# Merge gates of a head-pair loop: seven half-size block products per gate strip in place of direct products

### Which function is being tuned?

```
u = RMSNorm(x)                                   # 288 x 2048
gates = sigmoid(u @ w_in[:, gate columns])       # three gates of 2048 columns each
o_a = RWKV-7 time mixing (16 heads of 64, a recurrence over the tokens)   # 288 x 1024
o_b = sparse attention, o_m = attention into a memory                     # 288 x 1024 each
mixed = gates[0] * (o_a @ p_a) + gates[1] * (o_b @ p_b) + gates[2] * (o_m @ p_m)
h = x + mixed @ w_o
```

### Which lines change?

Each gate strip is now a two by two block product after Strassen's pattern, as the w_o strips were before: seven products of 8 chunks and 144 tokens each, in place of two tiles of 16 chunks and 288 tokens. The sums of token blocks are formed once on VectorE (three in the unused buffer FORM, one over a quarter of `uT` itself); GpSimd forms four sums of weight blocks for each of the 24 gate strips; ScalarE copies products 1, 2 and 4 out of the banks, VectorE adds products 3, 5, 6 and 7, and one tanh over both tiles of a strip follows where there was one for each tile. A filler step is now half a gate product (4 chunks, 144 tokens) or a quarter of a p_b or p_m product (2 chunks, 288 tokens): 58 steps a pair where there were 32, placed 10 ahead of the gram products, 4 behind them, 1 and 3 at each level, 1 and 1 in each round, 2 between rounds and behind the last one, 3 behind the mean, and the 5 left behind the variance. The load of the state and the wait for the stored state move.

```diff
+        def factors(r, tokens):
+
+            b11, b12, b21, b22 = quarters(r % RING)
+            lo, hi = tokens[:, 0:8, :], tokens[:, 8:16, :]
+            return ((b11, lo[:, :, LO]), (b22, FS4), (b21, hi[:, :, LO]), (b12, lo[:, :, HI]), (b22, FS1), (b11, FS2), (b21, hi[:, :, HI]))
...
+        FIRST = {"gb": 0, "pb": 7, "gm": 9, "pm": 16, "ga": 18}
+        PER_PAIR = 25
+        GATE = {"gb": 0, "gm": 1, "ga": 2}
+        ST_WO = 3 * PAIRS
+
...
+            def weight_sums(n, r):
+
+                b11, b12, b21, b22 = quarters(r % RING)
+                pool.wait_ge(*slot_full(r))
+                nc.gpsimd.tensor_tensor(b12, b22, b12, ALU.subtract).then_inc(s("st_pool"), 1)
+                pool.drain()
+                pool.wait_ge(s("st_mm"), 7 * n + 1)
+                nc.gpsimd.tensor_tensor(b11, b12, b11, ALU.add).then_inc(s("st_pool"), 1)
+                pool.drain()
+                pool.wait_ge(s("st_mm"), 7 * n + 2)
+                nc.gpsimd.tensor_tensor(b22, b22, b11, ALU.subtract).then_inc(s("st_pool"), 1)
+                pool.wait_ge(s("st_mm"), 7 * n + 3)
+                nc.gpsimd.tensor_tensor(b21, b11, b21, ALU.subtract).then_inc(s("st_pool"), 1)
...
-                pair_in(j + 1)
+            for j in range(PAIRS):
+                weight_sums(3 * j, R_PAIR + 4 * j)
+                if j + 1 < PAIRS:
+                    pair_in(j + 1)
+                weight_sums(3 * j + 1, R_PAIR + 4 * j + 2)
+                if j + 1 < PAIRS:
+                    state_in(j + 1)
+                weight_sums(3 * j + 2, R_PAIR + 4 * j + 3)
                 pair_out(j)
...
+                todo = [(part, x, h) for part, count in PARTS for x in range(count) for h in range(2 if count == 7 else 4)]
...
+                def gate_half(part, x, h):
+
+                    n, r = 3 * j + GATE[part], R_PAIR + 4 * j + (0 if part == "gb" else GATE[part] + 1)
+                    if h == 0:
+                        gate_waits(part, x, n, r)
+                    w, tokens = factors(r, uT)[x]
+                    for c in range(4 * h, 4 * h + 4):
+                        ins = mm(merge_bank(j, part, x)[:, 0:HT], w[:, c, :], tokens[:, c, :], start=c == 0 and x < 6, stop=c == 7,
+                                 skip_group_check=x == 6)
+                    if h == 1:
+                        ins.then_inc(s("st_mm"), 1)
+
+                def gate_waits(part, x, n, r):
+
+                    if x == 0:
+                        pe.wait_ge(*slot_full(r))
+                    if x < 2:
+                        if part == "gb" and j:
+                            pe.wait_ge(s("st_dve"), 4 * n - 1 + x)
+                        elif part == "gb" and x:
+                            pe.wait_ge(s("u_forms"), 1)
+                        elif part != "gb":
+                            pe.wait_ge(s("mg_prod"), primed(4 * j + (1 if part == "gm" else 3) + x))
+                    elif x == 2:
+                        pe.wait_ge(s("st_act"), 3 * n + 1)
+                    elif x == 3:
+                        pe.wait_ge(s("st_act"), 3 * n + 2)
+                        pe.wait_ge(s("st_pool"), 4 * n + 1)
+                    elif x == 4:
+                        pe.wait_ge(s("st_dve"), 4 * n + 1)
+                        pe.wait_ge(s("st_pool"), 4 * n + 3)
+                    elif x == 5:
+                        pe.wait_ge(s("st_act"), 3 * n + 3)
+                    else:
+                        pe.wait_ge(s("st_dve"), 4 * n + 2)
+                        pe.wait_ge(s("st_pool"), 4 * n + 4)
+
+                def plain_quarter(part, x, h):
+
+                    k0, z0, g = (0, Z_Q, 0) if part == "pb" else (8, Z_MQ, 1)
+                    if h == 0:
+                        pe.wait_ge(*slot_full(R_PAIR + 4 * j + 1))
+                        pe.wait_ge(s("st_dve"), 4 * (3 * j + g) + 3 + x)
+                    wv = rslot[(R_PAIR + 4 * j + 1) % RING]
+                    for c in range(2 * h, 2 * h + 2):
+                        ins = mm(merge_bank(j, part, x), wv[:, k0 + c, P * x:P * x + P], Z[:, z0 + c, :], start=c == 0, stop=c == 7)
+                    if h == 3:
                         ins.then_inc(s("mg_mm"), 1)
-
-                def unit_waits(u, q):
...
-                merge_mms(5)
+                merge_mms(10)
...
-                merge_mms(2)
+                merge_mms(4)
...
-                    merge_mms(1)
+                    merge_mms(3)
...
+                    if r < NR - 1:
+                        merge_mms(2)
                 ins.then_inc(s("rw_y"), 1)
-                merge_mms(1)
+                merge_mms(2)
...
-                merge_mms(1)
+                merge_mms(3)
                 pe.wait_ge(s("rw_dev"), j + 1)
                 mm(bank[3][:, 0:T], blk, t1, start=True, stop=True)
                 mm(bank[4][:, 0:T], blk, kk, start=True, stop=True).then_inc(s("rw_var"), 1)
                 merge_mms(len(todo))
...
-                        act.wait_ge(s("mg_prod"), primed(4 * j + (0 if kind == "gb" else 1 + t)))
-                    A(dst, bank[u % 2][:, 0:T], ACT.Tanh, scale=0.5).then_inc(s("mg_exp"), 1)
+                def product_out(part, x):
+
+                    n = 3 * j + GATE[part]
+                    left, right = gate_tiles(j, part)
+                    act.wait_ge(s("st_mm"), 7 * n + x + 1)
+                    if part == "gm" and x < 2:
+                        act.wait_ge(s("mg_prod"), primed(4 * j + 1 + x))
+                    elif part == "gb" and x == 0:
+                        act.wait_ge(s("mg_prod"), primed(4 * j))
+                    dst = {0: left[:, HI], 1: right[:, LO], 3: right[:, HI]}[x]
+                    A(dst, merge_bank(j, part, x)[:, 0:HT], ACT.Copy).then_inc(s("st_act"), 1)
+
+                def gate(part):
+
+                    both = Z[:, Z_K + j:Z_V + j + 1:Z_V - Z_K, :] if part == "ga" else mgs
+                    act.wait_ge(s("st_dve"), 4 * (3 * j + GATE[part]) + 4)
+                    A(both, both, ACT.Tanh, scale=0.5).then_inc(s("mg_exp"), 1)
...
+                product_out("gb", 0)
+                product_out("gb", 1)
...
+                product_out("gb", 3)
+                gate("gb")
+                for x in (0, 1, 3):
+                    product_out("gm", x)
+                gate("gm")
+                for x in (0, 1, 3):
...
 
                 act.wait_ge(s("rw_var"), j + 1)
                 A(t2, bank[3][:, 0:T], ACT.Sqrt, scale=1.0 / HD_A, bias=vec["eps"][:, 0:1]).then_inc(s("rw_std"), 1)
-                gate(9)
+                gate("ga")
...
+                return ap.unsqueeze(1).to_broadcast([P, 2, HT])
+
+
+            def third_out(n, b, left, scale):
+
+                dve.wait_ge(s("st_mm"), 7 * n + 3)
+                dve.wait_ge(s("st_act"), 3 * n + 1)
+                V.scalar_tensor_tensor(left[:, LO], b[:, 0:HT], scale, left[:, HI], ALU.mult, ALU.add).then_inc(s("st_dve"), 1)
+
+            def fifth_out(n, b, right, scale):
+
+                r2 = right.rearrange("p (a t) -> p a t", a=2)
+                dve.wait_ge(s("st_mm"), 7 * n + 5)
+                dve.wait_ge(s("st_act"), 3 * n + 3)
+                V.scalar_tensor_tensor(r2, twice(b[:, 0:HT]), scale, r2, ALU.mult, ALU.add).then_inc(s("st_dve"), 1)
+
+            def sixth_out(n, b, left, right, scale):
+
+                r2 = right.rearrange("p (a t) -> p a t", a=2)
+                dve.wait_ge(s("st_mm"), 7 * n + 6)
+                V.scalar_tensor_tensor(left[:, HI], b[:, 0:HT], scale, left[:, HI], ALU.mult, ALU.add).then_inc(s("st_dve"), 1)
+                dr()
+                V.tensor_tensor(r2, r2, twice(left[:, HI]), ALU.add)
+
+            def seventh_out(n, b, left, right, scale):
+
+                dr()
+                dve.wait_ge(s("st_mm"), 7 * n + 7)
+                V.scalar_tensor_tensor(left[:, HI], b[:, 0:HT], -scale, right[:, HI], ALU.mult, ALU.add).then_inc(s("st_dve"), 1)
+                dr()
+
             def mix(t, tile, rows=P):
...
                     n += 1
             mixes(1)
 
...
             V.memset(kn, 1.0)
+            V.tensor_tensor(FS1, u21, u22, ALU.add)
             mixes(4)
...
             dve.wait_ge(s("kn_mm"), PAIRS)
...
+            V.tensor_tensor(FS4, u12, FS2, ALU.subtract)
...
             mixes(4 * U_ALL)
+            V.tensor_tensor(u21, u11, u21, ALU.subtract).then_inc(s("u_forms"), 1)
...
                 dr()
+                gate_out("gb", 2)
                 dve.wait_ge(s("rw_exp"), j + 1)
...
                 dve.sem_inc(s("rw_hat"), 1)
+                gate_out("gb", 4)
...
+                gate_out("gb", 5)
...
+                        gate_out("gb", 6)
...
+                        merge("pb", 0)
                     elif l == 2:
-                        merge(3)
+                        merge("pb", 1)
...
+                        gate_out("gm", 2)
                 dve.sem_inc(s("rw_s0"), 1)
+                gate_out("gm", 4)
...
-                        merge(5)
-                    elif r == 3:
...
```

(182 more changed lines are left out.)

15 lines of the change are left out of this document (1 added, 14 removed).

### What did one profiled run look like?

How to read it: one execution, slowest core, us unless ns; L and a number is a source line. 1 busy time by engine, 2 the same in 40 slices (tenths; PEclk the granted TensorE clock), 3 DMA queues, 4 the chain that set the end, 5 groups by cost and what they waited for, 6 DMA issues and landing times.

```text
span 2071.3 us, 27544 instructions
## 1 busy us (share of the span) xinstructions
PE 1999.1 (97%) x11565; PEld 1362.7 (66%) x11565; DVE 631.2 (30%) x1689; ACT 262.4 (13%) x643; POOL 138.7 (7%) x151
## 2 busy tenths in 40 slices
PE   8999999999999999999999999999995999899997
PEld 6767888777777777777777777778883333333332
DVE  3063222212222443534435345333113222121212
ACT  2221111122111010110101101000111000000002
POOL 0010000000000000000000000013550000000000
PEclk9999999999999999999999999999997999999999
DMA  9563433443235142341433413376435999999997
GB/s 303 106 185 122 135 122 122 162 134 111 85 123 158 50 127 90 120 126 43 127 101 110 127 43 124 117 248 215 144 136 205 429 427 426 428 428 426 429 422 277
DMA packets 196703, 404.51 MB, mean 195 GB/s; under 512 B 11648, under 2 KB 166112, under 8 KB 181472
## 3 DMA queue, kind: packets, MB, share of 16 engines
q1 hardware_dynamic: 187616, 379.50, 50.3%
q0 software_dynamic: 6304, 19.14, 3.4%
q10 hardware_dynamic: 2656, 4.06, 0.6%
HBM read 392.01 MB, written 10.67 MB: 194 GB/s over the span
## 4 chain that ended last, share of the span: by engine, by line
PE 88%; DMA 8%; DVE 1%; issue 1%; SPq 1%; DVEq 0%; another core or an unknown queue 0%; ACT 0%; ACTq 0%
PE bank L815 20%; PE bank L1021 19%; PE bank L1023 7%; PE bank L1172 6%; PE bank L1281 6%; PE bank L812 5%; PE bank L1314 3%; DMA Z<-in_w 3%; PE bank L1131 3%; DMA SC<-in_w 3%; PE bank L1331 2%; DMA ring<-in_w 2%; PE bank L1264 2%; PE bank L1072 1%; PE bank L1066 1%; PE bank L779 1%
## 5 line engine op out<-in xcount | busy, mean ns | idle before, releaser
L815 PE MATMUL bank<-uT,ring 128*128 128x288 f32 x1696 | 428.1, 408 | 0.5 <-DVE uT L1770 0.5
L1021 PE MATMUL bank<-uT,ring 128*128 128x288 f32 x1536 | 406.4, 414 | 0.0
L815 PEld LDWEIGHTS bank<-uT,ring 128*128 128x128 f32 x1696 | 317.1, 190 | 88.7 <-issue 6.2
L1021 PEld LDWEIGHTS bank<-uT,ring 128*128 128x128 f32 x1536 | 282.6, 190 | 79.0 <-issue 3.1
L1023 PE MATMUL bank<-Z,ring 128*128 128x288 f32 x512 | 140.5, 417 | 0.0
L812 PE MATMUL bank<-ring,Z 128*128 128x256 f32 x512 | 117.4, 382 | 0.0
L1023 PEld LDWEIGHTS bank<-Z,ring 128*128 128x128 f32 x512 | 92.6, 189 | 25.6 <-issue 1.4
L812 PEld LDWEIGHTS bank<-ring,Z 128*128 128x128 f32 x512 | 95.4, 190 | 16.1 <-issue 2.3
L1281 PE MATMUL bank<-ring,Z 128*64 128x512 f32 x256 | 91.4, 623 | 8.3 <-issue 8.3
L1281 PE MATMUL bank<-Z 128*64 128x512 f32 x256 | 90.2, 618 | 4.4 <-issue 4.4
L1606 ACT ACTIVATE Z<-bank 128x288 f32<-128x288 f32 x48 | 19.7, 411 | 584.0 <-PE bank L1021 584.0
(11 more groups left out here) (437 smaller groups left out, 2187.9 us busy)
## 6 DMA issues: line engine op xcount, KB each, us to landing
ring<-in_w_in SPq DMA_DIRECT2D x102, 1024.0 KB, 7.8
Z<-in_w SPq DMA_DIRECT2D x31, 2048.0 KB, 30.2
ring<-in_w SPq DMA_DIRECT2D x30, 2048.0 KB, 30.6
SC<-in_w SPq DMA_DIRECT2D x21, 2048.0 KB, 29.1
FORM<-in_w SPq DMA_DIRECT2D x10, 2048.0 KB, 34.1
ring<-in_w_mem_kv SPq DMA_DIRECT2D x16, 1024.0 KB, 6.6
ring<-in_w_o SPq DMA_DIRECT2D x16, 1024.0 KB, 6.7
ring<-in_p_b SPq DMA_DIRECT2D x8, 1024.0 KB, 10.5
```

The source lines that it names most:

```text
L815: ins = mm(b[:, 0:T], wv[:, c, P * t:P * t + P], uT[:, c, :], start=c == 0, stop=c == KC - 1)
L1021: ins = mm(b[:, 0:T], wv[:, c, P * t:P * t + P], uT[:, c, :], start=c == 0, stop=c == last - 1)
```

### What were the times without the change?

| | |
|---|---|
| Median of three runs | 2073.68 us (2071.14 to 2074.35) |
| The profiled execution | 2073.1 us, span 2071.3 us |
| PE busy | 1999.1 us (97%) |
| VectorE, ScalarE, GpSimd busy | 631.2, 262.4, 138.7 us |
| Mean granted TensorE clock | 0.985 |

### What happened to the run time?

New time over old: 1.0262, so slower.

The changed kernel takes 2127.12 us (median of three runs, 2126.96 to 2128.37) against 2073.68 before: a ratio of 1.0262, 95% interval 1.0247 to 1.0276. It is 53 us slower, where 2039 us was forecast.

What follows compares the result with a forecast made beforehand. TensorE, never still in the head-pair loop, was taken as the bound: 42 us gained, less 3 behind the last pair, 1 to 2 for token forms and 4 for VectorE, leaves about 34: 2039 us, range 2027 to 2059.

Steps and rivals of the forecast that it cites:

- the term for VectorE: Over all head pairs: twelve more small VectorE operations a pair and some level waits missed by tenths, an estimated 4 us.
- its sums come in time for TensorE: Gate products: a GpSimd sum takes 2.35 us, two lie between products one and five; products two to four, 5.8 us, cover them.
- The rival: VectorE's longer chain, slowed beside GpSimd, comes late; TensorE waits over 5 us in each pair: about 2078 us; slower, chance 0.08.
- The gain on TensorE: Loop over head pairs: cheaper gate products, less the added costs, leave about 34 us of gain.
- the price of the w_o stage: Gate products at that stage's 136 ns a record: 2688 records take 366 us in place of 406, 40 us less.
- the sum took 42: Gate products at half of 242 ns gain 47 us, less 5 us for three more filler visits in each of eight pairs.
- the five half steps behind the variance: Filler of 4.85 us beside VectorE's 4.4 us; the next pair covers later take-outs, behind the last pair an estimated 3 us.

### Why was the prediction wrong?

**Main cause.** GpSimd's sums of weight blocks hold up VectorE. At the start of each pair three sums of a gate strip and the first of the next strip fall on the chain by which VectorE makes the operands of the recurrence's gram products. Four operations on it, with both inputs in SBUF or copying and scaling within SBUF, are held until a sum ends: from 0.82, 0.49, 0.33 and 0.43 us before they went to 2.83, 2.42, 2.31 and 3.91 in one pair. With the sums left out and every signal kept (the gates are then not the reference's), the changed kernel took 2041.3 us in place of 2127.1, so they cost 86 us and turn a gain of 31 us into a loss of 53. Four such sums a pair that nobody used, three of them at the pair's start, put into the kernel before, took it from 2072.2 to 2126.6 us.

**How the 86 us reach the end.** By the profiles of the changed kernel with and without sums, TensorE's wait for VectorE in front of the fifth of the pair's first seven block products makes up 61.3 us (eight times, 7.7 on the mean), and its busy time 24.6 us (1988.4 against 1963.8): behind the standstill the granted clock is 0.50, 1.2 of 2.4 GHz, and 16 records of that product take 4.21 us where 16 of an earlier one took 2.12 at 1.00. The Trainium skill ("TensorE: Matmul & The Clock Gate", What's actually happening) gives 1.2 GHz for an idle TensorE and 2.4 GHz for a busy one; this trace agrees, with the clock at 0.50 behind 8 us of idling and at 1.00 in the busy rest of the pair.

**The step that failed** is the term for VectorE: its twelve added operations a pair (fifteen, by the counts after) and waits missed by tenths in the levels were to cost an estimated 4 us over all pairs. In its place the sums' hold on VectorE cost 86 us. The term priced VectorE by rows taken while GpSimd was idle, and asked of GpSimd only whether its sums come in time for TensorE. They do: 2.35 us each was right (2.38 measured), and the wait was not for them. What VectorE does while they run has no price in the sum; it stood only among the ways to be wrong. The rows could have raised the question, though not answered it: in the w_o stage, where GpSimd formed such sums before the change, VectorE's sum of two tiles in SBUF took 0.458 us, and from 1460 to 1482 us it fell where no sum ran. An operation measured beside an idle engine has no price beside a busy one.

**Which operations are held.** The Trainium skill ("SBUF — State Buffer", Who interferes with whom) says that VectorE and GpSimd share a pair of SBUF ports by a lock that is held for a whole instruction, and that VectorE wants it for an operation with two SBUF inputs or in a two-port mode. This case agrees on both points: the held operations have two SBUF inputs or are the copy and the scaling, which the section lists among those that can enter such a mode; beside a sum an operation with one input in PSUM (the memory of the banks, which TensorE writes) kept its 0.46 us and the reciprocal, with one SBUF input, its 1.94; and with each sum cut into four instructions the prefix sum took 1.16 us in place of 2.59 and the kernel 2070.0 us, although GpSimd was busy for longer.

**The rival was named and under-weighted.** The prediction's way to the slower side was just this, VectorE slowed beside GpSimd, with over 5 us of wait a pair and 2078 us, at a chance of 0.08. The wait was 7.7 us a pair, and the clock behind it, which that price left out, added 3.1 us a pair; so it came out 49 us short.

**What was right.** The gain on TensorE: 34 us were forecast net, and without the sums the kernel was 31 us faster (its span 33 us shorter). One term was mis-sized: the gate products' busy time fell by 35 us (371.1 against 406.4), where the price of the w_o stage promised 40 and the sum took 42. A likely reason, which no run shows by itself, is that the steps are half as long, so a larger share of them pays the start beside the recurrence's small products. One was missing: the products by p_b and p_m, in steps of two chunks in place of four, took 145.6 us in place of 140.5. The order of the filler and the five half steps behind the variance cost no wait in the loop: without the sums TensorE waits for nothing there, and behind the last pair for 2.9 us (0.5 before), where 3 had been set. VectorE's place for the third take-out was no cause either: moved ahead, the kernel took 2125.4 us and the wait stood in front of the gram products.

What stays open: of the 3.91 us of the fourth operation, 1.4 us lie ahead of the sum's start as the profile shows it, while GpSimd issues transfers. With the unused sums in the kernel before, the same operation lay beside such transfers with no sum close behind, and took 0.43 us. Spans on GpSimd are rough in this profile, and no run separates the two.

### What carries over to other kernels?

Work that is moved to GpSimd is not free because GpSimd was idle: lay its instructions beside VectorE's on the timeline, and where VectorE's operations with two inputs in SBUF, or its copies and scalings within SBUF, are on the path, count for each the rest of the GpSimd instruction that it meets. Short GpSimd instructions limit that, and so does a place where VectorE reads banks or transposes: in the changed kernel's levels the sums ran beside VectorE and TensorE did not wait. One scaling in the way is enough to undo this: an unused sum in the levels of the kernel before met one, held it for 2.87 us in place of 0.25, and TensorE waited 1.2 us in six of the eight pairs. And price a wait of TensorE with the clock behind it: here each 8 us of standstill cost another 3 us.

### What did the runs show that was not expected?

The hold lasts for the rest of the running instruction and the owner changes between instructions: VectorE's prefix sum began its work as a sum ended, and the next sum then took 2.67 us in place of 2.35. With each sum cut into four instructions 57 of the 86 us came back, and 29 us were still lost to the kernel without sums: by the profiles 16.3 us in waits in front of the fifth product, 6.8 in front of the gram products and 6.7 in TensorE's busy time.
